# Order, homes and limit of the expert row gathers in a decoder layer

**Profile.** One profiled execution on the slowest core, in us unless ns is written; L12 is line 12 of the kernel. 1 busy time (PEld: TensorE's weight loads), 2 busy tenths in 40 slices (PEclk: granted clock), 3 DMA queues, 4 the chain that ended last, 5 costly groups with the idle time before them and its releaser, 6 DMA issues.

```text
span 216.3 us, 3931 instructions; the slowest of 8 cores (213.1 to 216.3 us)
## 1 busy us (share of the span) xinstructions
PE 135.2 (63%) x1504; PEld 96.4 (45%) x1504; DVE 126.9 (59%) x444; ACT 66.2 (31%) x165; POOL 60.7 (28%) x77
## 2 busy tenths in 40 slices
PE   5799989999999998788584081006600000178672
PEld 4699969888868785685362040002200000022120
DVE  0199886748884534621229748999978798610001
ACT  2673288766863652311314222030000000000000
POOL 5000007000000000000007785856646566571000
PEclk9999999999999999999999755555575555555998
DMA  5999999999999999999999999999999999999721
GB/s 138 257 321 330 323 332 327 336 332 332 320 332 339 323 338 318 314 355 327 338 321 327 314 327 335 333 317 304 302 311 305 321 344 333 327 309 320 297 109 30
DMA packets 13874, 66.08 MB, mean 305 GB/s; under 512 B 2739, under 2 KB 2995, under 8 KB 8736
## 3 DMA queue, kind: packets, MB, share of 16 engines
q1 hardware_dynamic: 5696, 37.00, 52.4%
q0 software_dynamic: 8064, 28.77, 40.9%
q10 hardware_dynamic: 96, 0.07, 0.1%
HBM read 70.48 MB, written 0.13 MB: 326 GB/s over the span
## 4 chain that ended last, share of the span: by engine, by line
DMA 52%; PE 19%; DVE 7%; POOL 6%; issue 6%; ACT 5%; SPq 2%; DVEq 0%; POOLq 0%; ACTq 0%
DMA spare_room<-uv_rows,weighed_i 21%; DMA room<-weights 18%; DMA room<-uv_rows,expert_i 13%; PE ps L510 8%; PE ps L522 3%; POOL spare_room L485 3%; ACT w_hi L904 3%; POOL room L480 2%; PE ps L601 2%; PE ps L535 1%; PE ps L583 1%; SPq L401 1%; PE ps L624 1%; PE ps L668 1%; ACT room L883 1%
## 5 line engine op out<-in xcount | busy, mean ns | idle before, releaser
L837 PE MATMUL ps<-room,k_memt 128*32 128x256 f32 x192 | 18.7, 509 | 55.1 <-DMA room<-uv_rows,weighed_i 36.8
L837 PEld LDWEIGHTS ps<-room,k_memt 128*32 128x32 f32 x192 | 6.0, 132 | 67.7 <-DVE k_memt L1504 52.6
L480 POOL DMA_INDIRECT room<-uv_rows,expert_i x8 | 7.7, 966 | 78.1 <-DVE expert_i L1450 75.6
L1482 DVE SCALAR_TENSOR_TENSOR room<-room,ps 128x1024 f32<-128x1024 f32 x20 | 24.1, 1218 | 5.3 <-DMA room<-uv_rows,expert_i 5.0
L601 PE MATMUL ps<-room,turned 128*32 128x256 f32 x192 | 13.3, 423 | 10.6 <-DMA room<-weights 10.4
L492 POOL DMA_INDIRECT room<-uv_rows,weighed_i x16 | 15.8, 990 | 10.2 <-DMA spare_room<-uv_rows,expert_i 2.9
L1151 DVE TENSOR_TENSOR ring_lo<-room,w_hi 128x2048 fp32r<-128x2048 f32 x6 | 13.7, 2289 | 4.6 <-ACT w_hi L904 4.5
L1099 ACT ACTIVATE acts<-dots,root_of 128x4 f32<-128x4 f32 (+1 forms) x9 | 2.7, 299 | 42.6 <-DVE room L1482 23.9
L522 PE MATMUL ps<-stage,x_room 128*128 128x256 f32 x64 | 14.2, 381 | 0.0
L1528 DVE TENSOR_TENSOR mem_rows<-mem_rows,ps 64x256 f32<-64x256 f32 x1 | 0.4, 414 | 23.1 <-PE ps L837 23.1
L601 PEld LDWEIGHTS ps<-room,turned 128*32 128x32 f32 x192 | 6.6, 119 | 15.6 <-issue 12.7
(11 more groups left out here) (247 smaller groups left out, 296.5 us busy)
## 6 DMA issues: line engine op xcount, KB each, us to landing
room<-weights SPq DMA_DIRECT2D x31, 1024.0 KB, 18.8
room<-weights SPq DMA_DIRECT2D x2, 512.0 KB, 10.0
mem_rows<-mem SPq DMA_DIRECT2D x1, 1024.0 KB, 25.8
stage<-keys SPq DMA_DIRECT2D x1, 1024.0 KB, 11.1
x_room<-first_x SPq DMA_DIRECT2D x1, 608.0 KB, 6.0
x_room<-late_x SPq DMA_DIRECT2D x1, 512.0 KB, 7.5
room<-uv_rows,expert_i POOLq DMA_INDIRECT x20, 29.4
room<-uv_rows,weighed_i POOLq DMA_INDIRECT x16, 24.3
```

The lines of the kernel that those rows point to most:

```text
L480: pool.indirect_dma_start(out=gathered[home], out_offset=None, in_=uv_rows, in_offset=bass.IndirectOffsetOnAxis(ap=picked, axis=0),).then_ ...
L837: ins = pe.matmul(ps[q * OWN:(q + 1) * OWN, EXPERT_BANK, 0:FQ], spread[:, j, :], v_homes[j][:, q * FQ:(q + 1) * FQ], start=(j == 0), stop= ...
L1482: dve.scalar_tensor_tensor(row, row, 1.0, x_rep, ALU.mult, ALU.mult, accum_out=dots[:, j:j + 1]).then_inc(dots_done, 1)
```

**Starting point.**

| what | before |
|---|---|
| median of 3 runs | 216.26 us (215.79 to 217.0) |
| the profiled execution's own time | 218.19 us |
| its span, slowest core (core 5) | 216.3 us |
| span of the other cores | 213.1 to 215.5 us |
| busy: PE, DVE, ACT, POOL | 135.2, 126.9, 66.2, 60.7 us |
| DMA moved by the core | 66.08 MB, mean 305 GB/s |
| chain that ended last | DMA 52%, PE 19%, DVE 7%, POOL 6% |
| first and last gather issued | 113.62 and 194.46 us |

**Reference program.**

```python
def peer_ffn(x_n, w_q, sub_keys, u, v):          # u, v: (16384, 1024)
    q = (xc @ w_q).reshape(128, 8, 2, 128)
    sc = einsum('thpc,hpnc->thpn', q, sub_keys)
    top_s, top_i = lax.top_k(sc, 16)
    cand_s = top_s[:, :, 0, :, None] + top_s[:, :, 1, None, :]
    cand_i = top_i[:, :, 0, :, None] * 128 + top_i[:, :, 1, None, :]
    best_s, best_pos = lax.top_k(cand_s, 16)
    experts = take_along_axis(cand_i, best_pos)
    g = softmax(best_s)
    ue, ve = take(u, experts), take(v, experts)
    act = gelu(einsum('td,thkd->thk', xc, ue), approximate=False)
    y = einsum('thk,thkd->td', g * act, ve)

h = x
h = h + mixing(rmsnorm(h)) @ w_out               # dilated and stick-breaking attention
h = h + memory_cross_attention(rmsnorm(h), rmsnorm(mem))
h = h + peer_ffn(rmsnorm(h))
```

**Change tried.** The number of whole columns stays 8 and that of split ones 24, but the whole ones are now the last, 24 to 31. The order of the gathers is: the u rows of columns 0 to 23; then eight times two columns of v rows and one whole column; then the v rows of columns 16 to 23. Instead of 19 transfers under way the limit is a burden of 24, where a whole column counts 6, u rows 3 and v rows 2 (19 stays the number of semaphores). Eleven columns of v rows get places that no dot product holds, the others and the whole columns places that a known dot product frees. TensorE uses the columns in another order (`USED_IN`). The experts are found in groups of 7, then 8 columns, in three VectorE instructions for a group instead of one for each column, and VectorE goes to the second half's choice after one dot product instead of two.

```diff
--- before.py
+++ after.py
@@ -89,11 +89,18 @@
 
 SPANS = [(j, j + GROUP) for j in range(0, COLS - GROUP, GROUP)] + [(j, j + 2) for j in range(COLS - GROUP, COLS, 2)]
 SPAN_OF = {j: m for m, (first, last) in enumerate(SPANS) for j in range(first, last)}
-MERGED = 8
-GATHERS = [("uv", j) for j in range(MERGED)]
-GATHERS += [(table, j) for table in ("u", "v") for j in range(MERGED, COLS)]
-
-PICKED = [0, 1, 2] + list(range(GROUP, COLS + 1, GROUP))
+WHOLE = range(COLS - 8, COLS)
+SPLIT_COLS = range(COLS - len(WHOLE))
+GATHERS = [("u", j) for j in SPLIT_COLS]
+for _i, _j in enumerate(WHOLE):
+    GATHERS += [("v", 2 * _i), ("v", 2 * _i + 1), ("uv", _j)]
+GATHERS += [("v", j) for j in range(2 * len(WHOLE), len(SPLIT_COLS))]
+
+USED_IN = [*range(14), *range(24, 28), *range(14, 18), 28, 29, *range(18, 21), 30, 31, *range(21, 24)]
+assert sorted(USED_IN) == list(range(COLS))
+
+
+PICKED = [0, 1, 8, 16, 24, 32]
 
 EXPERTS = NKEY * NKEY
 ABSENT = 4.0 * EXPERTS
@@ -101,22 +108,33 @@
 FIRST_SLOTS = 4
 GSLOTS = FIRST_SLOTS + WSLOTS
 
+
+
+BURDEN, UNDER_WAY = {"uv": 6, "u": 3, "v": 2}, 24
 DONE_SEMS = 19
 
 
+def must_have_landed(n):
+
+    first = max(n - DONE_SEMS + 1, 0)
+    while sum(BURDEN[table] for table, _ in GATHERS[first:n + 1]) > UNDER_WAY:
+        first += 1
+    return first - 1
+
+
+
 
 SPARE = 9
-U_HOMES = list(range(MERGED)) + list(range(GSLOTS, GSLOTS + SPARE)) + list(range(MERGED, GSLOTS))
-
-
-
-V_HOMES = GSLOTS * [None] + [GSLOTS - 1 + k for k in range(len(U_HOMES) - GSLOTS + 1)]
-V_HOMES += list(range(COLS - len(V_HOMES)))
-
-
-def last_dot(h):
-
-    return max(range(h, COLS, len(U_HOMES)))
+U_HOMES = list(range(FIRST_SLOTS)) + list(range(GSLOTS, GSLOTS + SPARE)) + list(range(FIRST_SLOTS, GSLOTS))
+
+
+
+V_OWN = 11
+V_AFTER_U = [None] * V_OWN + list(range(FIRST_SLOTS, FIRST_SLOTS + SPARE)) + [U_HOMES.index(h) for h in range(8, GSLOTS)]
+assert len(V_AFTER_U) == len(SPLIT_COLS) and max(V_AFTER_U[V_OWN:]) + len(U_HOMES) >= len(SPLIT_COLS)
+
+WHOLE_SLOTS = [3, 4, 5, 6, 7, 0, 1, 2]
+WHOLE_AFTER_U = [max(j for j in SPLIT_COLS if U_HOMES[j % len(U_HOMES)] == slot) for slot in WHOLE_SLOTS]
 
 
 AHEAD = 4
@@ -274,6 +292,7 @@
         best_pos = take(2, TOPK).bitcast(U32)
         qp = take(2, 4, 2, OWN)
         expert, gate = take(2, TOPK), take(2, TOPK)
+        stage_rows = take(2, D)
         match = junk[:, 0:TOPK * NCAND].rearrange("p (k c) -> p k c", k=TOPK)
         expert_i = sb("expert_i", [P, 2, TOPK], I32)
         weighed_i = sb("weighed_i", [P, COLS], I32)
@@ -289,7 +308,16 @@
 
         unsplit = [spare_room[:, i * D:(i + 1) * D] for i in range(2 * HI_SLOTS)]
         u_homes = [place[:, 0:D] for place in gathered] + unsplit + [mem_rows[:, 0, :], gained_four, h_four]
-        v_homes = [gathered[j][:, D:2 * D] if h is None else u_homes[U_HOMES[h]] for j, h in enumerate(V_HOMES)]
+
+        v_homes = [gathered[slot][:, D:2 * D] for slot in range(8, GSLOTS)]
+        v_homes += [stage_rows[:, 0, :], stage_rows[:, 1, :], key_room[:, 0:D], key_room[:, D:2 * D]]
+        v_homes += [x_rows[:, 1, :], normed[:, 1, :], junk[:]]
+        assert len(v_homes) == V_OWN
+        v_homes += [u_homes[U_HOMES[h]] for h in V_AFTER_U[V_OWN:]]
+
+        def whole_row(j):
+            return gathered[WHOLE_SLOTS[WHOLE.index(j)]]
+
         x_rep = bank(5, 2)
         EXPERT_BANK = 7
 
@@ -365,7 +393,7 @@
 
         def landed(engine, table, j):
 
-            round_, left = divmod(GATHERS.index((table if j >= MERGED else "uv", j)), DONE_SEMS)
+            round_, left = divmod(GATHERS.index(("uv" if j in WHOLE else table, j)), DONE_SEMS)
             engine.wait_ge(gather_done[left], 16 * (round_ + 1))
 
         def pair_sums(engine, dst, src, pairs, at_):
@@ -457,38 +485,39 @@
 
             halves = uv_rows.rearrange("e (w d) -> (e w) d", w=2)
             for n, (table, j) in enumerate(GATHERS):
-                if table in ("u", "uv"):
+                if j in PICKED and table != "v":
+                    pool.wait_ge(experts_ready, PICKED.index(j) + 1)
+                if table == "u":
                     home, before = U_HOMES[j % len(U_HOMES)], j - len(U_HOMES)
-                    if j in PICKED:
-                        pool.wait_ge(experts_ready, PICKED.index(j) + 1)
                     if home == GSLOTS + SPARE - 2:
                         pool.wait_ge(rep_turned, 1)
                     if home == GSLOTS + SPARE - 1:
                         pool.wait_ge(h_rows_turned, 1)
                     if before >= 0:
                         pool.wait_ge(dots_done, before + 1)
+                    elif FIRST_SLOTS <= home < GSLOTS:
+                        pool.wait_ge(w_used, NW - WSLOTS + home - FIRST_SLOTS + 1)
+                elif table == "v":
+                    if V_AFTER_U[j] is not None:
+                        pool.wait_ge(dots_done, V_AFTER_U[j] + 1)
+                    pool.wait_ge(v_picked, SPAN_OF[j] + 1)
                 else:
-                    home = j
-                    if V_HOMES[j] is not None:
-                        pool.wait_ge(dots_done, last_dot(V_HOMES[j]) + 1)
-                if (table != "v" and before < 0 or table == "v" and V_HOMES[j] is None) and FIRST_SLOTS <= home < GSLOTS:
-                    pool.wait_ge(w_used, NW - WSLOTS + home - FIRST_SLOTS + 1)
-                if n >= DONE_SEMS:
-                    landed(pool, *GATHERS[n - DONE_SEMS])
+                    pool.wait_ge(dots_done, WHOLE_AFTER_U[WHOLE.index(j)] + 1)
+                if must_have_landed(n) >= 0:
+                    landed(pool, *GATHERS[must_have_landed(n)])
                 picked = expert_i[:, j // TOPK, j % TOPK:j % TOPK + 1].bitcast(U32)
-                if table == "uv":
-                    pool.indirect_dma_start(
-                        out=gathered[home], out_offset=None, in_=uv_rows,
-                        in_offset=bass.IndirectOffsetOnAxis(ap=picked, axis=0),
-                    ).then_inc(gather_done[n % DONE_SEMS], 16)
-                elif table == "u":
+                if table == "u":
                     pool.indirect_dma_start(
                         out=u_homes[home], out_offset=None, in_=halves,
                         in_offset=bass.IndirectOffsetOnAxis(ap=picked, axis=0),
                     ).then_inc(gather_done[n % DONE_SEMS], 16)
+                elif table == "uv":
+                    pool.indirect_dma_start(
+                        out=gathered[WHOLE_SLOTS[WHOLE.index(j)]], out_offset=None, in_=uv_rows,
+                        in_offset=bass.IndirectOffsetOnAxis(ap=picked, axis=0),
+                    ).then_inc(gather_done[n % DONE_SEMS], 16)
                 else:
 
-                    pool.wait_ge(v_picked, SPAN_OF[j] - SPAN_OF[MERGED] + 1)
                     pool.indirect_dma_start(
                         out=v_homes[j], out_offset=None, in_=halves,
                         in_offset=bass.IndirectOffsetOnAxis(ap=weighed_i[:, j:j + 1].bitcast(U32), axis=0),
@@ -828,14 +857,15 @@
             peer_scores(1)
 
 
-            for j in range(COLS):
+            for j in USED_IN:
                 pe.wait_ge(spread_ready, SPAN_OF[j] + 1)
                 landed(pe, "v", j)
+                row = whole_row(j)[:, D:2 * D] if j in WHOLE else v_homes[j]
                 for q in range(QUADS):
-                    if j == COLS - 1 and q == QUADS // 2:
+                    if j == USED_IN[-1] and q == QUADS // 2:
                         ins.then_inc(v_used, 1)
                     ins = pe.matmul(ps[q * OWN:(q + 1) * OWN, EXPERT_BANK, 0:FQ], spread[:, j, :],
-                                    v_homes[j][:, q * FQ:(q + 1) * FQ], start=(j == 0), stop=(j == COLS - 1))
+                                    row[:, q * FQ:(q + 1) * FQ], start=(j == USED_IN[0]), stop=(j == USED_IN[-1]))
                 ins.then_inc(v_used, 1)
 
         @block.scalar
@@ -1423,15 +1453,15 @@
                     if first == 0 or (half, eight) != (first // TOPK, first % TOPK // 8):
                         continue
                     group = slice(first % TOPK, first % TOPK + last - first)
-                    for k in range(group.start, group.stop):
-                        step.on(dve.scalar_tensor_tensor(match[:, k, 0:n], iota_cand[:, 0:n], best_at[:, half, k:k + 1],
-                                                         cand_id[:, half, 0:n], ALU.is_equal, ALU.mult,
-                                                         accum_out=expert[:, half, k:k + 1]))
-                    settle()
-                    if first < MERGED:
+                    these = match[:, group, 0:n]
+                    shape = [P, last - first, n]
+                    chain(dve.tensor_tensor(these, iota_cand[:, 0:n].unsqueeze(1).broadcast_to(shape),
+                                            best_at[:, half, group].unsqueeze(2).broadcast_to(shape), ALU.is_equal))
+                    chain(dve.tensor_tensor(these, these, cand_id[:, half, 0:n].unsqueeze(1).broadcast_to(shape), ALU.mult))
```

(23 more changed lines are left out.)

**Predicted.** The prediction took the DMA transfers to bound the kernel: 216.3 us, minus 1.5 us for the drain, plus 0.8 us for engines running dry, gave 215.6 us, with a range of 212.0 to 218.8 us.

**Outcome.** The kernel now needs 3.0% more time.

The changed kernel took 223.7 us (median of 6 runs, 222.45 to 226.05), the kernel before 216.6 us (215.79 to 217.99) in the same series: a ratio of 1.030, with a 95% interval of 1.023 to 1.038. It is slower, and beyond the range that was forecast. The profiled executions took 223.62 us after and 218.19 us before.

What follows compares the result with a forecast made beforehand.

Steps and rivals of the forecast that it cites:

- the bytes stay, so the end stays, but for the drain: Gather queue: 28.77 MB stay, so at 316 GB/s nothing is removed; only the 200 to 210 us drain can move.
- VectorE, ScalarE and TensorE sit behind the transfers: Where the change acts: transfers bound the kernel; only 0.70 us of matmul and the final addition follow the last one.
- The last whole column lands about 8 us ahead of the end: Kernel's end: eight v columns issued behind it take about 10 us, leaving enough for its 1.22 us dot product, gelu, matmul.
- DMA engines that now and then run dry under the tighter limit: During the gathers: the smaller amount allowed under way sometimes leaves engines without work, adding 0.8 us.
- the strongest way to slower: 90 us of gathers: engines repeatedly dry under about 4 MB, 2.7 us; without drain gain 219.0 us; slower chance 0.30.
- 1.5 us off for the drain: From 200 to 210 us: engines idle for 4.3 us of full work; less under way keeps them closer, saving 1.5 us.

**Why the prediction was wrong.**

**The main cause.** On the four cores of die 0, the signals between the engines (the semaphores by which one tells another that its work is done) come late while GpSimd issues gathers one right behind the other, in the kernel before as in the changed one. The engines then crawl from signal to signal. The old schedule hid it and the new one doesn't. On core 1 the experts of column 16 came at about the same time in both (GpSimd issued that column at 142.71 us before and at 141.82 us after), but before, 12.6 MB of transfers had been asked for ahead of it, and after, only 8.4 MB, since all of it were u rows. The DMA share from 140 to 150 us fell from 0.98 to 0.66, and from 160 to 170 us, where VectorE was behind with its dot products, from 0.99 to 0.75. That is 5.6 us of full work less than before. The last gather was issued at 206.62 us in place of 199.97 us, 6.65 us later, and the core ended 7.6 us later. The last 1 us is TensorE, which could finish its matmuls only after that last issue (8.26 us in one go where it had been 7.55 us, after a wait of 1.56 us where it had been 1.05 us). The kernel's time went from 216.6 to 223.7 us. The cores of die 1 don't crawl, and their median was 211.6 us after, but the time is that of the slowest core.

**The step that failed: the bytes stay, so the end stays, but for the drain.** The bytes did stay (66.08 MB before, 65.97 MB after). From that the prediction took the end to be the same too, moved only by how the DMA engines empty. What failed is that a DMA share of 1.00 was taken as given: it was read on core 5, which belongs to the die that doesn't crawl, and at 190 to 200 us. The sum had no term for what can be asked for ahead of the second half's picks. Moving the eight whole columns from the front to the end takes 4.2 MB, 13 us of transfers, from that reserve. The wait in question was in the trace of the kernel before: GpSimd stood 9.62 us for the experts of column 16 on core 1, and that cost nothing only because 19 transfers, many of them of 1 MB, were under way.

**VectorE, ScalarE and TensorE sit behind the transfers.** On die 1 this held in the kernel before, where a transfer ends the chain of cores 4 to 7; after the change TensorE ends it there too, with 88 matmuls in 6.0 to 6.3 us, though it cost no time that shows. On die 0 it was false. With the dot products of columns 0 to 7 put ahead of the second half's choice, into time in which VectorE stood idle, the second hole closed (0.75 to 1.01) and the time fell from 223.7 to 221.2 us. With transfers as the only limit that move would have given nothing.

**The last whole column lands about 8 us ahead of the end, which is enough for its dot product, gelu and matmul.** On die 0 it isn't the chain of that column that ends last but TensorE's backlog. On core 1, 98 matmuls, 12 columns of v rows, started after 210 us. From 202 to 209 us, while GpSimd issued the last gathers, TensorE started one or two matmuls at a time, 0.73 to 1.47 us apart.

**DMA engines that now and then run dry under the tighter limit: 0.8 us in the sum, and 219.0 us as the strongest way to slower.** The slower case had the right side and was still 4.7 us short, and the range ended at 218.8 us, below even that case. Its mechanism carries little. With the limit by size taken out of the changed kernel the holes stayed (0.59 and 0.76) and the time was 226.2 us. With the limit put alone into the kernel before, there was no hole of note from 113 to 190 us (a DMA share of 0.97 to 1.00 on core 1), and from 190 to 206 us the share was 0.85 there and 0.91 on core 4, which still ended at 211.0 us. The kernel took 223.7 us all the same, 7.1 us more, on die 0 alone, in a way that nobody had named: with less under way the v phase had no wait in it, GpSimd issued without a pause from 174 to 203 us, and TensorE hardly ran from 188 us until it was over. In the kernel before, GpSimd had stood 4.05 us for an index at 187 to 191 us, and TensorE, which had stood idle for 18.79 us, ran 48 matmuls from 186.7 to 193.3 us. So the limit alone brings the whole loss (223.7 us), the rest of the change without the limit brings it too (226.2 us), and together they cost no more (223.7 us).

**1.5 us off for the drain, the time at the end in which the DMA engines empty.** The tail did shorten, but nothing was gained by it. On cores 4 to 7 it was 16.4 to 21.8 us from the last issue to the end before and 11.4 to 12.2 us after, and the last issue came 1.6 to 6.5 us later. In the profiled executions die 1's median fell from 213.9 to 211.6 us, and was 210.6 us with the limit alone. Over all executions on one chip it was 209.9 to 212.0 us in the kernel before, 210.6 to 212.3 us with the limit alone and 211.3 to 213.0 us in the changed kernel without its VectorE parts: no gain shows.

**The picks in groups.** With them and the second dot product's place undone the kernel took 223.9 us: they were worth nothing that shows, as the sum had it by leaving them out.

**What is shown and what isn't.** That the crawl follows GpSimd's issuing is shown by runs in which a wait was added that stops GpSimd for a while: with GpSimd stopped after 8, 12 or all of the first 16 columns, TensorE's wait for ScalarE was 2.80, 9.41 and 14.73 us on core 1 (the first two on one chip, the last on another), though the transfers were at full share meanwhile (0.98 from 122 to 126 us with GpSimd stopped after 8). Transfers under way don't bring it: in the kernel before the wait on core 1 ended 3.2 us after GpSimd had stopped issuing, at a DMA share of 1.00. Why only the cores of die 0 have it, what in an issue holds the signals up, and when it sets in are open: with the limit alone TensorE ran 42 matmuls at full pace from 183.8 to 188.3 us on core 1, while GpSimd had issued without a pause since 174.2 us. That fewer bytes ahead of the late picks make the first hole is worked out from the bytes, with the limit and the picks excluded by runs; the order, the places and TensorE's order were not run apart from each other. The Trainium skill, DMA: Bandwidth & Descriptors, section "SWDGE vs HWDGE vs iDMA", says that GpSimd's cores write each descriptor into rings in SBUF; whether those writes are what signals wait behind, no run here shows. The Trainium skill, Perfetto Trace Analysis, section "DMA Instruction — SWDGE (GPSIMD)", says that a gather's bar ends when its descriptors are generated; the trace agrees: on core 4 the bars of the u rows last 0.94 us, and eleven of these gathers took a median of 12.3 us from issue to landing.

**What to carry to other kernels.**

Read the trace of every core, and of both dies, before calling a stage bound by transfers: a wait that costs nothing shows what the transfers under way are hiding, and a new order must bring at least as many bytes ahead of it. When a late decision (a pick, an index) gates further transfers, put the largest transfers that need no decision in front of it. A limit on what is under way can also take away a pause of the issuing engine that another engine lived on, as the 4.05 us at 187 to 191 us here.

**What the runs showed of the hardware.**

On cores 0 to 3 the other engines' signals came late while GpSimd issued indirect gathers 1.21 to 1.26 us apart. For one copy by ScalarE between two of its matmuls TensorE waited 12.7, 13.3 and 12.4 us on cores 0 to 2 of the kernel before (on core 3 the matmuls ahead of it were themselves stretched to 135 us), and 9.7, 14.7, 4.7 and 15.7 us on cores 0 to 3 of the changed one; on cores 4 to 7 it was 0.5 us in both. An engine that needed a signal for each step moved in steps of about 0.73 us or a multiple of it, such as the 2.91 us between single matmuls. It ended 3 to 6 us after GpSimd's last issue: on core 1 the last gathers were issued at 199.97, 206.62 and 201.91 us in the kernel before, the changed one and the one with the limit alone, and TensorE was back at full pace at 202.99, 209.78 and 207.71 us. Where GpSimd paused 2 to 5 us between issues, with eight whole columns first and the limit on, TensorE waited 0.5 us on cores 0 to 3 too.
